# One adaLN gate of a retention layer: summed on VectorE instead of TensorE

### Which function is being tuned?

```python
mod = silu(c) @ ada_w + ada_b                       # c: 1024, ada_w: 1024 x 6144
sh1, sc1, gt1, sh2, sc2, gt2 = split(mod, 6)        # six rows of 1024
h = rms_norm(x, g1) * (1 + sc1) + sh1
q, k, v, g = split(h @ w_in)                        # 1024 -> 1024, 1024, 2048, 2048
y = (silu(g) * rms_norm(retention(rope(q), rope(k), v))) @ w_out
x = x + (1 + gt1) * y
h = rms_norm(x, g2) * (1 + sc2) + sh2
x = x + (1 + gt2) * (relu(h @ w1) ** 2 @ w2)
out = rms_norm(x, g_final)
```

### What does the change do?

GT1 leaves `LATE_MODS`. Its eight units keep their place in the stream, followed by its bias, and VectorE multiplies and adds them into `gt1_sum` (128x1024) by `mod_step`, as it does later for SH2 and GT2. TensorE's `late_mods` has two batches left, both SC2, after steps 3 and 7 of key set 4. The GT1 row is made by `mod_row`, two matmuls of 128x512 with ones, where it was four of 128x256 with `quad_rows`; `quad_rows`, `bias_rows`, their set-up and the bias' own transfer go.

```diff
-LATE_MODS = [("mod", m, k) for m in (GT1, SC2) for k in range(KT)]
-STREAM += LATE_MODS
+LATE_MODS = [("mod", SC2, k) for k in range(KT)]
+STREAM += [("mod", GT1, k) for k in range(KT)] + [("bias", GT1)] + LATE_MODS
...
             def read_late_mods():
                 dve.wait_ge(late_acc, len(LATE_MODS))
-                dve.wait_ge(bias_in, 16)
-                v.tensor_tensor(late_rows[:, :], bank[LATE_BANK][:, :], bias_rows[:, :], ALU.add).then_inc(late_made, 1)
+                v.tensor_scalar(late_rows[:, :], bank[LATE_BANK][:, 0:QUARTER], 1.0, None, ALU.mult).then_inc(late_made, 1)
+
+            def gate1_steps(first, count):
+                for k in range(first, first + count):
+                    mod_step(GT1, k, gt1_sum[:, :])
 
             rope(0)
             rope(1)
             weights_lo(W_K23 + 2, 1)
+            gate1_steps(0, 2)
             rope(2)
             weights_lo(W_K23 + 3, 1)
+            gate1_steps(2, 2)
             rope(3)
+            gate1_steps(4, 4)
+            bias_step(GT1, gt1_sum)
             rope(4)
             read_late_mods()
...
-            pe.wait_ge(k_read, 1)
-            late_mods(0)
-
             for n in range(4, 8):
...
-                    if n == 4 and kt == 3:
-                        late_mods(1)
-                    if n == 4 and kt == 7:
-                        late_mods(2)
-                    if n == 5 and kt == 3:
-                        late_mods(3)
+                    if n == 4 and kt in (3, 7):
+                        late_mods(kt // 4)
...
                         pe.wait_ge(k_read, 8)
-                        pe.wait_ge(quads_done, 1)
-                        for g in range(GROUPS):
-                            last = mm(bank[2 + g // 2][:, (g % 2) * QUARTER:(g % 2 + 1) * QUARTER], quad_rows[:, g, :],
-                                      late_rows[:, 0:QUARTER], start=True, stop=True)
-                        last.then_inc(row_done, 1)
+                        pe.wait_ge(mod_added, summed_through(("bias", GT1)))
+                        mod_row(gt1_sum, (2, 3))
```

More of the change, by code:

```diff
@@ L128, in summed_through @@
 def summed_through(unit):
-    return sum(x[0] in ("mod", "bias") and x[1] in (SH2, GT2) for x in STREAM[:POS[unit] + 1])
+    return sum(x[0] in ("mod", "bias") and x[1] in (GT1, SH2, GT2) for x in STREAM[:POS[unit] + 1])
 H_ORDER = [(0, 0), (1, 0), (0, 1), (1, 1)] + [(kt, part) for kt in range(2, KT) for part in range(2)]
@@ L236, in build @@
             h_own = sb("h_own", [P, 2, KT, P], F32R, into=c)
-            quad_rows = sb("quad_rows", [P, GROUPS, P], into=c)
+            gt1_sum = sb("gt1_sum", [P, D], into=c)
         with ExitStack() as c:
@@ L247, in build @@
         wsplit = sb("wsplit", [P, SPLIT_SLOTS, 2, UNIT], F32R)
-        late_rows = sb("late_rows", [P, 2 * QUARTER])
-        bias_rows = sb("bias_rows", [P, 2 * QUARTER])
+        late_rows = sb("late_rows", [P, QUARTER])
         quad_first = sb("quad_first", [P, 1])
@@ L279, in build @@
         h_made, h_hi, h_lo = sem("h_made"), sem("h_hi"), sem("h_lo")
-        cond_cols_done, quads_done = sem("cond_cols_done"), sem("quads_done")
+        cond_cols_done = sem("cond_cols_done")
         mod1_acc, mod1_read, mod1_summed, mods1_done = sem("mod1_acc"), sem("mod1_read"), sem("mod1_summed"), sem("mods1_done")
-        mod_added, late_acc, late_made, bias_in = sem("mod_added"), sem("late_acc"), sem("late_made"), sem("bias_in")
+        mod_added, late_acc, late_made = sem("mod_added"), sem("late_acc"), sem("late_made")
         h_own_done = sem("h_own_done")
@@ L385, in _ @@
                     sp.dma_start(col[:, :, :], col_d).then_inc(trig_in, 16)
-                    sp.wait_ge(setup_done, 3)
-                    sp.dma_start(bias_rows[0:P:QUAD, 0:QUARTER], bias[0].rearrange("(g c) -> g c", c=QUARTER)).then_inc(bias_in, 16)
                 group = SLOTS[SLOT[p]][0]
@@ L430, in _ @@
             pool.memset(power[:, :], -0.5).then_inc(setup_done, 1)
-            pool.memset(bias_rows[:, :], 0.0).then_inc(setup_done, 1)
             def inverse_root(into, value):
@@ L747, in _ @@
             last.then_inc(cond_cols_done, 1)
-            for g in range(GROUPS):
-                last = v.tensor_scalar(quad_rows[:, g, :], ones[:, :], ident[:, g * QUAD:g * QUAD + 1], None, ALU.mult)
-            last.then_inc(quads_done, 1)
             def read_x(i):
@@ L1132, in late_mods @@
                     pe.wait_ge(*arrived(POS[unit]))
-                    at = slice((m == SC2) * QUARTER, (m == SC2) * QUARTER + QUARTER)
                     for g in range(GROUPS):
-                        last = mm(bank[LATE_BANK][g * QUAD:(g + 1) * QUAD, at], cond_cols[:, k, :],
+                        last = mm(bank[LATE_BANK][g * QUAD:(g + 1) * QUAD, 0:QUARTER], cond_cols[:, k, :],
                                   staged_unit(POS[unit])[:, g * QUARTER:(g + 1) * QUARTER], start=k == 0, stop=k == KT - 1)
@@ L1344, in _ @@
             for c in range(2):
-                last = nc.tensor.transpose(bank[SC2_BANK][:, chunk(c)], late_rows[:, QUARTER + c * P:QUARTER + (c + 1) * P], ident[:, :])
+                last = nc.tensor.transpose(bank[SC2_BANK][:, chunk(c)], late_rows[:, chunk(c)], ident[:, :])
             last.then_inc(mod_cols_done, 1)
```

### What does the profiler show before the change?

How to read it: one execution, slowest core, us unless ns; L and a number is a source line. 1 busy time by engine, 2 the same in 40 slices (tenths; PEclk the granted TensorE clock), 3 DMA queues, 4 the chain that set the end, 5 groups by cost and what they waited for, 6 DMA issues and landing times.

```text
span 402.4 us, 5060 instructions; the slowest of 8 cores (399.5 to 402.4 us)
## 1 busy us (share of the span) xinstructions
PE 367.0 (91%) x1886; PEld 292.7 (73%) x1886; DVE 280.7 (70%) x380; ACT 213.4 (53%) x307; POOL 37.4 (9%) x48
## 2 busy tenths in 40 slices
PE   0795899998899999999999999989969999999993
PEld 0564577775578888889888887767848888888882
DVE  3645353694204489975799639988868889888874
ACT  3644232340001255857542239878369898797852
POOL 1220000056022231000000000011010000000000
PEclk9987999999999999999999999999997999999998
DMA  7999566247997069999889965799999999999801
GB/s 194 328 345 334 168 212 215 99 127 242 276 290 268 2 185 285 345 334 335 305 260 347 347 213 154 223 289 333 329 344 327 335 331 332 347 317 329 293 2 52
DMA packets 29058, 104.53 MB, mean 260 GB/s; under 512 B 3493, under 2 KB 3625, under 8 KB 28906
## 3 DMA queue, kind: packets, MB, share of 16 engines
q1 hardware_dynamic: 28522, 102.83, 79.0%
q0 software_dynamic: 368, 1.31, 1.0%
q10 hardware_dynamic: 144, 0.07, 0.1%
HBM read 103.67 MB, written 0.52 MB: 259 GB/s over the span
## 4 chain that ended last, share of the span: by engine, by line
PE 51%; issue 26%; DVE 11%; DMA 6%; ACT 2%; SPq 1%; POOL 1%; POOLq 0%; DVEq 0%; ACTq 0%
PE bank L1082 15%; PE bank L1083 14%; PE bank L1084 14%; DVE wsplit L718 6%; PE bank L1292 4%; DMA keys_stage<-mod_in 3%; DMA stage<-mod_in 3%; PE bank L1117 1%; PE bank L1135 1%; DVE bank L949 1%; DVE ut L718 1%; SPq L421 1%; PE bank L1106 1%; DVE z L968 1%; PE bank L1125 1%
## 5 line engine op out<-in xcount | busy, mean ns | idle before, releaser
L484 ACT ACTIVATE wsplit<-stage 128x1024 fp32r<-128x1024 f32 x60 | 62.4, 1061 | 79.6 <-PE bank L1084 45.4
L718 DVE TENSOR_TENSOR wsplit<-stage,wsplit 128x1024 fp32r<-128x1024 f32 x60 | 74.2, 1276 | 16.8 <-ACT wsplit L484 16.8
L1082 PE MATMUL bank<-xt,wsplit 128*128 128x512 f32 x128 | 53.3, 416 | 4.4 <-DVE xt L718 4.2
L1083 PE MATMUL bank<-xt,wsplit 128*128 128x512 f32 x128 | 51.1, 399 | 0.0
L1084 PE MATMUL bank<-xt,wsplit 128*128 128x512 f32 x128 | 50.9, 398 | 0.0
L718 DVE TENSOR_TENSOR wsplit<-mlp_stage,wsplit 128x1024 fp32r<-128x1024 f32 x32 | 37.4, 1219 | 6.4 <-ACT wsplit L484 6.3
L1082 PEld LDWEIGHTS bank<-xt,wsplit 128*128 128x128 f32 x128 | 24.6, 192 | 14.0 <-issue 3.7
L484 ACT ACTIVATE wsplit<-mlp_stage 128x1024 fp32r<-128x1024 f32 x32 | 31.6, 1058 | 0.0
L1082 PE MATMUL bank<-wsplit,h2t 128*128 128x512 f32 x64 | 26.6, 415 | 2.6 <-DVE h2t L718 2.6
L1084 PEld LDWEIGHTS bank<-xt,wsplit 128*128 128x128 f32 x128 | 24.7, 193 | 5.6
L1083 PEld LDWEIGHTS bank<-xt,wsplit 128*128 128x128 f32 x128 | 24.8, 194 | 4.5
(11 more groups left out here) (177 smaller groups left out, 743.7 us busy)
## 6 DMA issues: line engine op xcount, KB each, us to landing
stage<-weights_in SPq DMA_DIRECT2D x60, 512.0 KB, 10.1
stage<-mod_in SPq DMA_DIRECT2D x32, 512.0 KB, 9.0
mlp_stage<-weights_in SPq DMA_DIRECT2D x32, 512.0 KB, 11.7
rows_stage<-weights_in SPq DMA_DIRECT2D x15, 512.0 KB, 11.0
stage<-xtok_in SPq DMA_DIRECT2D x11, 512.0 KB, 11.1
zt_stage<-weights_in SPq DMA_DIRECT2D x8, 512.0 KB, 10.5
x_stage<-weights_in SPq DMA_DIRECT2D x7, 512.0 KB, 10.8
keys_stage<-mod_in SPq DMA_DIRECT2D x6, 512.0 KB, 12.7
```

The lines of the kernel that those rows point to most:

```text
L484: act.activation(split_part(s, 0), staged_unit(p), ACT.Copy).then_inc(hi_made, 1)
L718: return v.tensor_tensor(into, value, high.bitcast(F32), ALU.subtract)
L1082: mm(into, stationary(0), moving(0), start=start, stop=False)
L1083: mm(into, stationary(0), moving(1), start=False, stop=False)
```

### How fast was the old version?

| | before |
|---|---|
| time, median of 3 runs (lowest, highest) | 405.07 us (403.47, 407.12) |
| the profiled execution's time | 404.29 us |
| its span, slowest core | 402.4 us |
| PE busy | 367.0 us (91%) |
| DVE busy | 280.7 us (70%) |
| ACT busy | 213.4 us (53%) |
| POOL busy | 37.4 us (9%) |
| transfers | 104.53 MB, mean 260 GB/s |
| DVE waiting for TensorE's key banks (L854) | 21.8 us |

### Faster or slower?

Change in run time: +3.2%.

| | before | after |
|---|---|---|
| time, median | 405.07 us (403.47 to 407.12) | 417.89 us (417.28 to 418.9) |
| ratio, 95% interval | | 1.0325 (1.029 to 1.0359) |
| span, mean of the eight cores | 401.1 us | 414.5 us |
| second rope's start, mean | 85.4 us | 85.7 us |
| from it to the eighth rope's start, mean | 59.0 us | 71.8 us |

The change made the kernel 12.8 us slower. VectorE turns the key sets one after the other, eight ropes in all, and the last three rows, read from its timeline on each core, say where the time went: 71.8 - 59.0 = 12.8 us lie between the second rope and the eighth. What comes before and behind that stretch kept its length within 0.4 us.

The account below looks back on a forecast made before the run. TensorE was taken as the limit, transfers close behind. Work done at 117.6 us before would end at 124.7: 7 us lost, the 4 saved included, reaching the end; 411.5 us, range 407.5 to 415.

Parts of the forecast that it names:

- GT1's matmuls saved about 4 us of TensorE: TensorE's GT1 line: the 64 small matmuls that go are half of its 128, some 4 us.
- VectorE has room for eight steps: VectorE: eight GT1 steps of 1.28 us, about 10 us, fit by length into its 13.1 us pause.
- The order: VectorE reads GT1 late, so units 5 to 7 are asked for 2.7 us later; TensorE wants SC2 at 95.6, not 107.6.
- TensorE idle "some 15 us": TensorE, wanting SC2 units 0 to 3 at 95.6 us after four key steps, stands idle some 15 us.
- The length of a step, 1.28 us: VectorE's multiply-and-add steps for GT1: each taken as 1.28 us, eight about 10 us.
- The landing of the fourth SC2 unit: Asked for near 104 us, at 2 us per 512 KB unit, it lands at 111; that batch's last unit before: 109.4.
- What follows the landing: TensorE after the wait: the other four steps done by 117 us, second batch by 119, next four steps by 124.7.
- The baseline: The kernel before had the same TensorE work, batches and key steps, done at 117.6 us.
- The way in which it might not be slower: SC2 units land by 103 us as fewer transfers compete; saved matmuls leave 404 us; chance of within 1%: 20%.

### Why the prediction had the side right and the size wrong

The prediction was 411.5 us (407.5 to 415), that is 6.4 us slower; measured was 417.9, 12.8 us slower. The main cause is the one it named. TensorE works in program order, the change puts its first batch of SC2 matmuls four key steps earlier while the units it needs arrive later (the fourth unit's matmuls began 28.5 us behind the second rope, before 23.4), and TensorE stood idle for these units 15.4 us on the slowest core, where the kernel before waited 2.4 us for all its units of GT1 and SC2. With the two batches moved behind key sets 5 and 6 and nothing else, the wait nearly went (0.4 us on the mean of the cores, 14.6 in the change) and the kernel took 402.2 us, 1.0% faster than the kernel before. What failed are two terms of the sum: the moment at which the last unit of the first batch lands, because the steps on VectorE were taken too short, and the work behind it, which was reckoned at full clock. Distances below are counted from the start of the second rope and are means of the eight cores, if nothing else is said.

**GT1's matmuls saved about 4 us of TensorE: right.** They are gone and nothing else of TensorE's work grew.

**VectorE has room for eight steps: right in effect, not in length.** They took 15.5 us on the slowest core, more than the 13.1 us pause they were to fit into. But with the batches moved away VectorE still did all eight, at 15.6 us together, and the kernel was faster than before. Here its work cost only through the moment at which it let a buffer go.

**The order: right.** The fourth SC2 unit's buffer is that of GT1's seventh, which VectorE reads behind four ropes, in its third group of steps. With the two batches put back to where the kernel before had SC2's, and nothing else, the kernel took 412.4 us: 5.5 us less, the four steps then done inside the wait. One part of the order goes unsaid in the prediction, though its buffers have it right: GT1's bias row, 4 KB, now takes a buffer of the ring for itself, so each of these SC2 units follows the GT1 unit one later than before. The third and the fourth of them were asked for 2.2 us apart; no run took this away by itself.

**TensorE idle "some 15 us": close, partly by luck.** The sum had 15.4 us from the moment TensorE was ready to the fourth unit, with the matmuls of three units in it. Measured, that stretch was 17.8 us, of which 14.6 were idle.

**The length of a step, 1.28 us, failed.** It was read where VectorE has no GpSimd additions beside it. Placed right behind ropes, whose additions GpSimd then does, six of the eight steps took 1.8 to 2.3 us; the other two, one begun just before an addition and one behind the last, took 1.27 and 1.28. With those additions cut to 8 of 512 columns the steps took 0.74 (the first) and 1.28 us, the fourth unit came 4.1 us earlier and the kernel took 414.1 us, with 4.5 us less to the eighth rope. The trace before had the sign of it: GpSimd's addition took 1.3 us beside the ropes, which read PSUM, and 2.27 beside a split, which reads two SBUF operands. On the core of the trace before that was read:

```profile
86.32 1.29 POOL L456 TENSOR_TENSOR krot<-krot,scratch 128x512 f32<-128x512 f32 x1
87.29 1.41 DVE L718 TENSOR_TENSOR wsplit<-stage,wsplit 128x1024 fp32r<-128x1024 f32 x1
87.58 2.27 POOL L455 TENSOR_TENSOR krot<-krot,scratch 128x512 f32<-128x512 f32 x1
```

The Trainium skill's page "SBUF — State Buffer", section "SBUF: two separate sides", says that VectorE and GpSimd share one port pair as an exclusive lock, taken among others by a VectorE operation with two SBUF inputs against a GpSimd one that reads SBUF. By that rule ropes are free and splits and steps of two SBUF operands are not, and the traces agree (0.68 us for a rope's part, beside GpSimd or not). They lean to turns rather than to a shared rate: a step begun 0.16 us before an addition kept its 1.27 us while the addition took 2.24, and from there the two engines ended in turn, about 1.1 us apart. Two SBUF operands are not the only case: the first step, with one SBUF operand of full size, took 1.78 us in place of 0.75.

**The landing of the fourth SC2 unit, forecast at 111 us, came out too early for this reason.** Counted from the second rope, which was at 84.9 us on the core that was read, it was predicted at 26.1 us and measured at 28.5. Two errors are in this. The unit was to be asked for near 104 us, that is at 19.1; it was asked for at 23.7, and with the additions cut short at 18.2 on seven of the eight cores. From there to its matmuls the prediction had 7.0 us, and it was 4.8 in the change and 5.9 with the additions cut short. So the queue was reckoned too slow, and hid part of what the short steps did.

**What follows the landing, 8 us to the end of the second batch, failed: it took 10.4 us.** The prediction reckoned every matmul at full speed. The granted clock fell to 0.50 in the wait and stayed there for some products: 0.63 us a matmul, not 0.39. With useless matmuls in the waits the same stretch took 8.2 to 8.4 us on six of the eight cores; by the eighth rope that was worth 1.4 us, the fillers having delayed the batch by 0.6 us. The page "TensorE: Matmul & The Clock Gate" of the Trainium skill, section "What's actually happening", has an idle array at 1.2 GHz and a busy one at 2.4, and the trace agrees with both levels, 0.50 and 1.00.

**The baseline.** The kernel before had done the same work 32.7 us behind the second rope on the core that was read, but 31.6 on the mean of eight, 1.1 us.

These three differences, 2.4 for the landing, 2.4 for the work behind it and 1.1 for the baseline, less 0.2 us by which the last four key steps were reckoned too long, are the 5.7 us between the forecast loss of 7.1 us and the measured 12.8. That the loss passes to the end was right: from the eighth rope on, the two kernels take 256.6 and 257.0 us.

**The way in which it might not be slower,** SC2 landing by 103 us, did not happen; even with the additions cut short the earliest core had its fourth unit at 108.0.

### What carries over to other kernels?

When a sum moves from one engine to another, ask who now frees the buffers, when, and which engine asks, in program order, for the data that waits for them. Put a matmul that depends on a transfer behind work that is ready, until its data has surely landed: here two moved lines turned 3.3% slower into 1.0% faster. Take the length of a VectorE step on SBUF operands from a place where GpSimd works beside it as it will there. And look for slow matmuls behind a long wait of TensorE: here they made the work behind 14.6 us of waiting 2.4 us longer than reckoned.

### What did the runs show that was not expected?

- A VectorE step on 128x1024 floats took 1.28 us alone and 2.10 to 2.28 beside GpSimd's additions; the one with a single SBUF operand of full size went from 0.75 to 1.78, a factor of 2.4. The last four took 7.07 us together, and their mean hides this: two of them took 2.10 and two 1.27 and 1.28.
- Matmuls put into a wait kept the clock up but gained only 1.4 us by the eighth rope. Where the wait was shorter, GpSimd's additions being cut, the same matmuls delayed the fourth unit's by 1.6 us (26.1 in place of 24.5). With 34 and 6 of them ahead of the first two units and none behind, TensorE was busy 2.70 of 5 us on the slowest core, and 0.68 of full clock was granted in the next 5 us.
- With the batches behind key sets 5 and 6, VectorE waited 14.7 us for TensorE with two ropes held up behind it, and the kernel with that wait was the fastest of all.
